# Another order of token tiles, and of the convolution blocks behind them, in the front of a hybrid attention and convolution layer

## The diff under test

The groups of tiles come in the order 0 to 3, 4 to 7, 16 to 18, 8 to 11, 12 to 15, context. `TILES` maps the position in this order to a tile. A block's steps are queued after the last group that writes into it, so block 1 is queued in the second group as before, block 2 in that of tiles 8 to 11, and blocks 3 and 4 both in that of tiles 12 to 15. Once block 3 is queued, two steps of the queue are taken at a time where the first is a `uload`, `conv`, `convs` or `convt`.

```diff
-GROUPS = [(0, 4), (4, 4), (8, 4), (12, 4), (16, 3)]
+GROUPS = [(0, 4), (4, 4), (16, 3), (8, 4), (12, 4)]
+TILES = [t0 + j for t0, n in GROUPS for j in range(n)]
...
-    return list(range(GROUPS[g][0], GROUPS[g][0] + GROUPS[g][1]))
+    first = sum(n for _, n in GROUPS[:g])
+    return list(range(first, first + GROUPS[g][1]))
...
-            if g >= len(GROUPS) - 1 and conv and conv[0] and conv[0][0] in ("convs", "convt"):
+            if last and conv and conv[0] and conv[0][0] in ("uload", "conv", "convs", "convt"):
                 pops = 2
...
-                        conv = loads + conv + [None] * max(0, 6 - len(conv))
+                        last = b == NCB - 2
+                        conv = loads + conv + [None] * max(0, (3 if last else 6) - len(conv))
...
                 elif kind == "v":
                     t = step[1]
-                    g = group_of(t)
+                    g = group_of(TILES.index(t))
...
-                    src = x_d[i * 128:(i + 1) * 128, :] if i < NT else ctx_d[(i - NT) * 128:(i - NT + 1) * 128, :]
+                    src = x_d[TILES[i] * 128:(TILES[i] + 1) * 128, :] if i < NT else ctx_d[(i - NT) * 128:(i - NT + 1) * 128, :]
```

More of the change, by code:

```diff
@@ L116, in schedule @@
     out += [("turn", 2), ("turn", 3)]
-    conv = []
+    conv, last = [], False
     for g in range(len(GROUPS) + 1):
```

## The computation

```python
h  = modulate(rms_norm(x, g_norm1), sh1, sc1)
hc = modulate(rms_norm(ctx, g_norm1), csh1, csc1)
q, k, v, a, g = jnp.split(h @ w_in, SPLITS, axis=-1)          # 5 x 512 columns
k_c, v_c = jnp.split(hc @ w_in[:, 512:1536], 2, axis=-1)
y_na = neighbourhood_attention(q, k, v, k_c, v_c, key_tok, bias)   # 8 x 16 window + 256 context keys
u    = a * jax.nn.sigmoid(g)                                  # GLU
u    = depthwise_conv(u, conv_w, conv_b)                      # width 31
y_cv = jax.nn.silu(layer_norm(u, ln_g, ln_b))
x  = x + gt1 * (concatenate([y_na, y_cv]) @ w_out)
h2 = modulate(rms_norm(x, g_norm2), sh2, sc2)
x  = x + gt2 * conv_ffn(h2, w_up, ffn_w, ffn_b, w_down)       # width 3 conv, SiLU gate
return rms_norm(x, g_final)
```

## Where the time went without the edit

| what | value |
|---|---|
| device time, median of 3 runs | 1013.77 us (1011.25 to 1020.96) |
| the profiled execution | 1005.2 us, slowest core's span 1003.2 us (core 3) |
| spans of all cores | 993.1 to 1003.2 us, granted clock 0.969 to 0.979 |
| TensorE (PE) busy | 886.7 us, 88% |
| VectorE (DVE), ScalarE (ACT), GpSimd (POOL) busy | 686.2, 545.4, 409.0 us |
| PE busy, 218 to 250 us | 31.67 of 32.00 us, clock 1.00 |
| PE busy, 250 to 290 us | 31.16 of 40.00 us, clock 0.91 |
| PE busy, 290 to 300 and 300 to 310 us | 6.06 and 7.64 of 10.00 us each, clock 0.66 |
| PE busy, 450 to 1003 us | 527.08 of 553.00 us, clock 0.99 |

### Its profile

The page is one execution under the profiler, slowest core; times in us unless marked ns, Lnnn a source line. Parts: engine busy times, 40 slices in busy tenths (PEclk is TensorE's granted clock), DMA queues, the critical chain, the costliest instruction groups (busy, mean ns, idle before and its releaser), DMA issues.

```text
span 1003.2 us, 20812 instructions; the slowest of 8 cores (993.1 to 1003.2 us)
## 1 busy us (share of the span) xinstructions
PE 886.7 (88%) x7084; PEld 511.6 (51%) x7084; DVE 686.2 (68%) x1109; ACT 545.4 (54%) x887; POOL 409.0 (41%) x513
## 2 busy tenths in 40 slices
PE   0389999999857878889989999999999999999974
PEld 0234454555537767754544555555555555555442
DVE  4346455555466787655988878877766866866786
ACT  1022334435477878757565545555555555555664
POOL 3012021122012322200018757667666756755774
PEclk9999999999978999999999999999999999999997
DMA  9996142433486968713414315134224213300223
GB/s 172 172 201 165 44 106 71 95 85 59 101 157 83 120 81 100 96 65 120 128 36 63 43 27 77 26 43 59 28 27 64 38 21 45 52 12 1 85 106 147
DMA packets 58727, 80.80 MB, mean 81 GB/s; under 512 B 6145, under 2 KB 43265, under 8 KB 58626
## 3 DMA queue, kind: packets, MB, share of 16 engines
q0 software_dynamic: 42208, 41.76, 29.8%
q1 hardware_dynamic: 16418, 37.73, 12.6%
HBM read 99.38 MB, written 8.39 MB: 107 GB/s over the span
## 4 chain that ended last, share of the span: by engine, by line
PE 70%; DVE 10%; ACT 7%; issue 7%; DMA 3%; POOL 1%; DVEq 0%; ACTq 0%; another core or an unknown queue 0%; POOLq 0%
PE psbig L534 15%; PE psbig L735 13%; PE psbig L742 13%; PE psbig L756 13%; ACT sb_pT L825 5%; PE psbig L661 4%; DMA sb_wmS<-w_mod 3%; PE psbig L703 3%; PE psbig L619 3%; PE psbig L674 2%; DVE sb_xm L1103 1%; DVE sb_gl L1091 1%; PE psbig L575 1%; ACT sb_gl L860 1%; DVE sb_xm L1065 1%
## 5 line engine op out<-in xcount | busy, mean ns | idle before, releaser
L1182 POOL TENSOR_TENSOR sb_vl<-sb_vl,sb_v 128x410 f32<-128x410 f32 (+3 forms) x114 | 128.3, 1125 | 229.6 <-DVE sb_vl L1097 229.2
L735 PE MATMUL psbig<-sb_h2T,sb_wupg 128*128 128x412 bf16 (+3 forms) x912 | 173.9, 335 | 9.2 <-DVE sb_gl L1094 9.2
L742 PE MATMUL psbig<-sb_h2T,sb_wupv 128*128 128x412 bf16 (+3 forms) x912 | 173.2, 334 | 0.0
L756 PE MATMUL psbig<-sb_wdn,sb_hid 128*128 128x512 bf16 x704 | 166.3, 381 | 4.8 <-POOL sb_hid L1189 3.7
L534 PE MATMUL psbig<-sb_hT,sb_win 128*128 128x512 bf16 (+3 forms) x672 | 137.0, 360 | 6.6 <-DVE sb_hT L943 5.3
L1189 POOL TENSOR_TENSOR sb_hid<-sb_sl,sb_vl 128x410 bf16<-128x410 f32 (+3 forms) x114 | 127.4, 1117 | 24.8 <-POOL sb_vl L1182 24.3
L825 ACT ACTIVATE sb_pT<-psbig 128x896 bf16<-128x896 f32 (+1 forms) x136 | 118.3, 903 | 26.3 <-PE psbig L661 23.7
L735 PEld LDWEIGHTS psbig<-sb_h2T,sb_wupg 128*128 128x128 bf16 x912 | 88.7, 99 | 82.4 <-issue 11.2
L860 ACT ACTIVATE sb_gl<-psbig,sb_fcb,sb_fcw 128x410 f32<-128x410 f32 (+3 forms) x114 | 77.1, 677 | 97.8 <-PE psbig L735 97.8
L742 PEld LDWEIGHTS psbig<-sb_h2T,sb_wupv 128*128 128x128 bf16 x912 | 89.0, 99 | 66.0 <-issue 0.9
L1103 DVE TENSOR_TENSOR sb_xm<-psbig,sb_xm 128x1024 f32<-128x1024 f32 x96 | 115.9, 1216 | 3.1 <-PE psbig L756 3.1
(11 more groups left out here) (138 smaller groups left out, 1235.7 us busy)
## 6 DMA issues: line engine op xcount, KB each, us to landing
sb_xt<-x SPq DMA_DIRECT2D x19, 512.0 KB, 5.2
sb_wm<-w_mod POOLq DMA_DIRECT2D x16, 512.0 KB, 8.4
sb_xr<-x SPq DMA_DIRECT2D x16, 512.0 KB, 3.9
out<-sb_xm SPq DMA_DIRECT2D x16, 512.0 KB, 2.7
sb_wdn<-w_down POOLq DMA_DIRECT2D x22, 256.0 KB, 4.6
sb_wupg<-w_up POOLq DMA_DIRECT2D x32, 128.0 KB, 3.2
sb_wupv<-w_up POOLq DMA_DIRECT2D x32, 128.0 KB, 3.1
sb_bst<-btab SPq DMA_DIRECT2D x8, 448.0 KB, 4.8
```

The costliest lines, as they stand in the source:

```text
L735: mm = T.matmul(PS[bg][:, 0:no + 2], wupg[s][:, kc, i * 128:(i + 1) * 128], h2T[:, kc, o0:o0 + no + 2], start=(kc == 0), stop=(kc == 7))
L742: mm = T.matmul(PS[bg + 1][:, 0:no + 2], wupv[s][:, kc, i * 128:(i + 1) * 128], h2T[:, kc, o0:o0 + no + 2], start=(kc == 0), stop=(kc == 7))
L756: mm = T.matmul(PS[b0 + half][:, :], hid[:, i, t * 128:(t + 1) * 128], wdn[s][:, i, half * 512:(half + 1) * 512], start=(i == 0), stop=(i ...
L1182: G.tensor_tensor(vl[k][:, 0:no], vl[k][:, 0:no], v2[k][:, 0:no], ALU.add).then_inc(g_va, 1)
```

## Measured

New time over old: 1.0208, so slower.

| | device time, median | slowest core's span in the profile |
|---|---|---|
| before | 1014.27 us (1011.25 to 1020.96, 4 runs) | 1003.2 us |
| changed | 1035.11 us (1033.53 to 1037.83, 4 runs) | 1033.6 us |

The ratio is 1.0208, with a 95% interval of 1.019 to 1.0226. My forecast was 1019 us, with a range of 1010 to 1027.

The account below looks back on a forecast made before the run. The front was taken as bound by TensorE up to about 250 us, then by chains through VectorE and ScalarE. Terms of 7 + 2 = 9 us more at most, cut to about 5, gave 1019 us, range 1010 to 1027.

Parts of the forecast that it names:

- The waits that the prediction named: In the front up to the last convolution step: 11 us of waits added for about 4 us removed.
- Two transposes waiting for normalised rows: Short group, now third: turn 11 idles about 2 us for a tile's normalised rows, turn 12 some 1.5 us for VectorE.
- block 1's LayerNorm: Only three q steps and the mean's spreading cover its chain from sums to root: about 4 us of wait.
- block 3's convolution behind its own load: Three k steps, 5.3 us, stand between load and convolution, where issue plus landing take 8 or more: about 2.5 us.
- The 2.9 us wait ahead of block 3's inverse root: At the spreading of block 3's inverse root: the change removes this 2.9 us wait, of which perhaps 1 us stays.
- The tail from the last convolution step to the attention: Chain of 17.7 us before: a context step of 1.05 us moves ahead, VectorE work comes 1 us later; 2 us more.
- waits for banks: Projections in the front: the forecast listed no wait for their banks to be emptied, so no size.
- the clock: End of the front, 0.66 around 290 to 310 us: counted only in the faster alternative, where it stays full, giving 1008 us.
- the discount: Overlaps between the waits and spare time in the attention take some back: 9 us at most becomes about 5 us.

## Review

### Why the prediction was wrong

The forecast was slower by about 5 us, in a range of 1010 to 1027 us; the kernel became slower by 21 us (ratio 1.0208, interval 1.019 to 1.0226), to 1035.1 us. The direction was right.

**The main cause.** TensorE, which sets the pace of the front, lost its cover in two places that the new order made. One is the group of tiles 16 to 18, moved from last to third, whose steps are 128 columns wide: in the 45.6 us around it TensorE idles 10.4 us, where the stretch before idled 0.02 us, and its clock falls to 0.85. The other is block 3's convolution, for which only four k steps, 7.1 us, now stand behind the GLU whose output its load copies: 4.3 us of wait. With the steps mixed within the short group and the next tiles normalised earlier, the groups' order kept, the ratio went from 1.0208 to 1.0129. With block 3's load freed of its wait, so that it copies wrong data but as much, it went to 1.0127, and with both to 1.008. With block 0's LayerNorm taken out of the short group as well it was 1.0064, and 15.7 of the front's 22 us were back.

**What was right.** The waits that the prediction named came, in sum at their price: 11 us of them for 4 us removed were forecast, and core 5 shows 10.9 for 3.2. Two transposes waiting for normalised rows were put at 2 and 1.5 us and took 1.3 and 1.2 us; block 1's LayerNorm, put at 4 us, took 3.7 us; block 3's convolution behind its own load, put at 2.5 us, took 4.3 us (12.3 us from the GLU to the convolution, where 8 or more had been counted, with four k steps beside it and not three). The 2.9 us wait ahead of block 3's inverse root went, with 0.45 us in its place, where 1 us was allowed. The tail from the last convolution step to the attention was forecast to grow by 2 us. It measured 17.6 to 17.7 us on the four cores with a clock of 0.97 in it and 20.2 us on the four with 0.75, against 17.5 us before; so at an undisturbed clock it grew by 0.1 to 0.2 us.

**The first step that failed: waits for banks, put at nothing.** The waits of the transposes for their rows were counted, but not those of the projections for their three banks. A u step of 1.06 us doesn't cover the tanh and the product that empty its banks, when ScalarE and VectorE serve them in order behind a tile's normalisation and a LayerNorm: 4.2 us in the short group of core 5. A run that normalised the tiles earlier removed the transposes' 2.5 us and won nothing that can be told from noise (1.0193; front 175.9 against 176.1 us), since the wait for the banks took its place: the two waits were one loop. The same wait stands, smaller, where block 2's LayerNorm now comes between the wide u steps of tiles 12 to 15: 2.1 us. Together that is 6.3 us.

**The second: the clock, put at nothing on the slower side.** The sum priced waits by their own length. On core 5 they came with 4.6 us of slower matmuls in the same front stretch (busy 143.46 to 148.04 us for the same 1,346 records, clock 0.99 to 0.95), and over the eight cores with 4.4 to 11.2 us. Behind the 4.3 us wait of block 3's convolution its first pair of steps took 4.64 us and the second 2.96 us.

**The third: the discount.** The prediction summed 9 us and then took 5, since overlaps and spare time in the attention should take some back. Nothing was taken back: at the median the cores reached the attention 22 us later, counted from block 0's LayerNorm, and the attention then took 148.0 us against 145.7.

**The sum once more.** On core 5, idle time: short group 10.4 us; block 3's convolution 4.3; banks in the group of tiles 12 to 15 2.1; block 3's root 0.45 against 2.9; the tail's two waits 8.7 against 7.5; a LayerNorm wait of 0.3 gone. That is 15.3 us more, and the clock's 4.6 makes 19.9, which is the growth of its front.

**What stays open.** With block 3's load freed the time fell by 8 us, where its profile shows 3 us less in the front at the median and 8 us less on three cores. Two things on record narrow this. The profiled execution was the longest of four, by 3 to 4 us on its median core. And the changed kernel itself had a lower clock on cores 0 to 3 behind the attention (568.2 to 573.5 us against 563.6 to 564.2), which neither this kernel nor the others had; against the kernel with early normalisation, which lacks that too, the gain is 6.3 us. Open as well is why the clock of the same steps held on some cores and fell on others, 0.97 or 0.75 in the tail. And with all three edits TensorE still waited 4.3 us in the short group of core 0, 1.3 us of it for block 1's LayerNorm; this rest was not removed by an experiment, so that the loss of the new order with a perfectly filled short group is not known; 0.6% is the least that was seen, with block 3's load freed.

### What to carry to other kernels

When a group of narrow steps is moved from the end of a stage into its middle, price each narrow step against the in-order queues of the engines that empty its banks, not only against the data that it reads; and look for what stands in those queues. A single wait taken out of such a loop gave nothing here, as another of the same loop stood behind it; wide steps ordered beside the narrow ones did help. Do not discount a sum of waits by "overlap" unless a row shows slack after them, and add what the clock takes: here 4.4 to 11.2 us beside some 15 us of added idle time.

### What the runs showed of the hardware

The clock cost showed in a stretch that was dense before. Eight matmuls of 128 columns took 1.01 us at a granted clock of 0.50 and 0.61 us at 1.00, and the tail of the changed kernel had two lengths, core by core: 17.6 to 17.7 us at 0.97, or 20.2 us at 0.75 (in the experiments also 19.0 to 19.4 us at 0.86 to 0.90). Core 0 of the changed kernel:

```profile
292.70:312.90 20.20, 11.95 (x89) 7.65 (x90) 11.41 (x30) 10.55 (x13) 4.22 (x7) 0.75 0.45 121
```

The load of block 3, a chain of small copies inside SBUF, took longer than issue plus one landing would suggest. Its tile, core 5, 245 to 262 us:

```profile
L527 SPq DMA_DIRECT2D sb_u<-sb_ub x8: 587/942/2038, 248.6 to 257.0; - x8
L527 POOL DMA_DIRECT2D sb_u<-sb_ub x8: 551/551/610, 249.1 to 253.0; - x8
...
DMA to landing us min/median/max: 2.4/4.3/6.5
```

GpSimd issued its eight copies in 4.4 us, SyncE its eight in some 9 us, the last at 257.0 us; the convolution started at 260.0 us. The prediction had counted 8 us or more for issue and landing; from the GLU's last product (247.66 us) it was 12.3 us, and the four k steps between took 7.07 us of it. The Trainium skill, "DMA: Bandwidth & Descriptors", section "Anatomy of one DMA — SWDGE (gpsimd) path", puts the fixed part of one of GpSimd's transfers at about 2.0 us; the trace agrees in that none of GpSimd's eight landed in less than 2.7 us (median 4.3 us). What makes the median longer isn't shown.
